# Products of an identity and constants in four waits of TensorE ahead of the experts

**Profiler page.** The page is one execution under the profiler, slowest core; times in us unless marked ns, Lnnn a source line. Parts: engine busy times, 40 slices in busy tenths (PEclk is TensorE's granted clock), DMA queues, the critical chain, the costliest instruction groups (busy, mean ns, idle before and its releaser), DMA issues.

```text
span 1256.1 us, 18555 instructions
## 1 busy us (share of the span) xinstructions
PE 1073.2 (85%) x7700; PEld 596.6 (47%) x7700; DVE 614.1 (49%) x1035; ACT 381.7 (30%) x728; POOL 119.9 (10%) x91
## 2 busy tenths in 40 slices
PE   7999999999998988888998999996289999976400
PEld 4444444444445777666774445564244444432100
DVE  2131493460004978688797678522622232222197
ACT  0000220210003665565465465532021221211042
POOL 0021000100001000010100001010010000000174
PEclk9999979999999999899998999997589999988755
DMA  7281101001100000000007100054449998699262
GB/s 240 83 312 47 34 17 35 16 0 34 50 1 2 3 2 3 2 3 2 3 3 287 65 17 18 34 218 150 181 163 368 346 357 325 243 372 370 98 232 110
DMA packets 54439, 152.21 MB, mean 121 GB/s; under 512 B 8108, under 2 KB 32973, under 8 KB 47693
## 3 DMA queue, kind: packets, MB, share of 16 engines
q1 hardware_dynamic: 49164, 132.05, 28.5%
q0 software_dynamic: 5184, 18.88, 4.1%
HBM read 123.91 MB, written 27.00 MB: 120 GB/s over the span
## 4 chain that ended last, share of the span: by engine, by line
PE 66%; DVE 22%; DMA 5%; ACT 3%; issue 2%; SPq 1%; POOL 0%; POOLq 0%; DVEq 0%; ACTq 0%
PE pb L1416 23%; PE pb L1685 10%; PE pb L1626 8%; PE pb L1492 6%; PE pb L1411 4%; PE pb L1386 3%; DVE arena L1133 3%; DVE mixT L1342 2%; PE pz L1565 2%; PE pz L1386 2%; DVE arena L1375 2%; DMA mid<-in_moe_w_in 2%; DVE arena L1129 1%; PE pz L1549 1%; PE pb L1594 1%
## 5 line engine op out<-in xcount | busy, mean ns | idle before, releaser
L1416 PE MATMUL pb<-arena 128*128 128x512 f32 x672 | 291.9, 596 | 1.8 <-DVE arena L978 1.8
L1416 PEld LDWEIGHTS pb<-arena 128*128 128x128 f32 x672 | 127.9, 191 | 162.7 <-issue 161.6
L1492 PE MATMUL pb<-arena 64*64 64x64 f32 x2944 | 111.5, 226 | 14.8 <-DVE arena L1090 5.5
L1626 PE MATMUL pb<-mid,mixT 128*128 128x512 f32 x256 | 120.5, 606 | 1.3 <-DMA mid<-in_w_out 1.3
L1492 PEld LDWEIGHTS pb<-arena 64*64 64x64 f32 x2944 | 99.3, 139 | 34.7 <-issue 10.4
L1340 DVE TENSOR_SCALAR mixT<-mixT 128x256 f32<-128x256 f32 x20 | 5.9, 294 | 195.2 <-ACT mixT L906 195.2
L1685 PE MATMUL pb<-mid,mixT 128*128 128x512 f32 (+1 forms) x160 | 67.4, 636 | 13.4 <-DMA mid<-in_moe_w_in 6.7
L740 ACT ACTIVATE mid<-pb 128x512 f32<-128x512 f32 x26 | 15.5, 597 | 185.2 <-PE pb L1416 185.2
L1386 PE MATMUL pb<-cst,arena 128*128 128x128 f32 x352 | 60.5, 288 | 9.6 <-POOL arena L686 6.7
L1626 PEld LDWEIGHTS pb<-mid,mixT 128*128 128x128 f32 x256 | 46.2, 194 | 46.4 <-issue 45.7
L807 ACT ACTIVATE arena<-pb 128x512 f32<-128x512 f32 (+3 forms) x96 | 46.4, 483 | 55.2 <-PE pb L1386 55.0
(11 more groups left out here) (242 smaller groups left out, 1596.6 us busy)
## 6 DMA issues: line engine op xcount, KB each, us to landing
mid<-in_moe_w_in SPq DMA_DIRECT2D x10, 2048.0 KB, 12.6
arena<-in_w_in SPq DMA_DIRECT2D x21, 512.0 KB, 3.9
vt<-in_moe_w_in SPq DMA_DIRECT2D x5, 2048.0 KB, 12.2
arena<-in_moe_w_in SPq DMA_DIRECT2D x5, 2048.0 KB, 12.3
mid<-in_moe_w_down SPq DMA_DIRECT2D x10, 1024.0 KB, 9.6
y_d<-mixT SPq DMA_DIRECT2D x20, 512.0 KB, 6.5
arena<-in_moe_w_down SPq DMA_DIRECT2D x9, 1024.0 KB, 7.1
qk<-in_moe_w_in SPq DMA_DIRECT2D x8, 1024.0 KB, 12.3
```

Of the source, the lines that this page charges most:

```text
L1416: last = MM(o, wring[:, t % 4, k, :], xT[:, k, half * 512:(half + 1) * 512], start=k == 0, stop=k == KD - 1)
L1492: mm = MM(o[hs, q, :], lhs, rhs, start=first, stop=final)
L1626: last = MM(bank[6 + c], mixT[:, k, i * P:(i + 1) * P], wout[k][:, c * 512:(c + 1) * 512], start=n == 0, stop=n == 7)
```

**Old kernel.**

- time, median of 3 (lowest, highest): 1256.6 us (1253.85, 1259.67)
- profiled execution: its own time, its span: 1258.11 us, 1256.1 us
- TensorE busy, mean granted clock: 1073.2 us (85%), 0.927
- wait ahead of the last turn of x1, ended by GpSimd: 6.7 us, to 869.65
- wait ahead of the counts, ended by VectorE: 8.0 us, to 884.35
- wait ahead of the slot sums, ended by VectorE: 12.2 us, to 897.73
- wait ahead of the first gathered rows, ended by their DMA: 5.3 us, to 910.07
- a turn of x1 one tile earlier (858.48): 1.07 us

**Computes.**

```python
def grouped_moe(x, router_w, router_b, w_in, w_down):
    ...
    affinity = jax.nn.sigmoid((xf @ router_w).astype(jnp.float32))
    select = affinity + router_b.astype(jnp.float32)
    grouped = select.reshape(-1, N_EXPERT_GROUPS, EXPERTS_PER_GROUP)
    group_score = lax.top_k(grouped, TOP_K)[0].sum(-1)
    best_group = jnp.argmax(group_score, axis=-1)
    ...
    for e in range(N_EXPERTS):
        gu = xf @ w_in[e]
        h = jax.nn.silu(gu[:, :D_EXPERT]) * gu[:, D_EXPERT:]
        out = out + combine[:, e:e + 1] * (h @ w_down[e]).astype(jnp.float32)
    return out.reshape(b, s, d).astype(x.dtype)

def reference(...):
    ...
        mixed = jnp.concatenate([y_sb, y_da, y_sc, y_rw], axis=-1) @ w_out[l]
        x = layer_norm(DEEPNORM_ALPHA * x + mixed, ln_gain[l, 0], ln_bias[l, 0])
        ffn = grouped_moe(x, router_w, router_b, moe_w_in[l], moe_w_down[l])
        x = layer_norm(DEEPNORM_ALPHA * x + ffn, ln_gain[l, 1], ln_bias[l, 1])
```

**Modification.** A helper issues n products of the identity with 512 columns of the constants, into a PSUM bank (bank[3]) that is not read before other products overwrite it. It is called with 6, 8, 13 and 5 ahead of the four waits of the table.

```diff
+        IDLE = [6, 8, 13, 5]
...
+            def idle_products(n):
+
+                for _ in range(n):
+                    MM(bank[3], C(IDENT), cst[:, 0:4, :].rearrange("p a c -> p (a c)"), start=True, stop=True)
+
             def turn_x1(i):
+                if i == NT - 1:
+                    idle_products(IDLE[0])
                 pe.wait_ge(S["x1_ready"], i + 1)
...
+            idle_products(IDLE[1])
             pe.wait_ge(S["route_sel"], 1)
             selm = rt[:, 256:384]
             pe.wait_ge(S["rl_ev"], NT)
             MM(bank[0][:, 0:NT * NE], C(SU), selm, start=True, stop=True)
...
+            idle_products(IDLE[2])
             for s in range(2):
                 pe.wait_ge(S["slot_hot"], s + 1)
...
             last.then_inc(S["slot_sum"], 1)
+            idle_products(IDLE[3])
```

**Effect.** Run time went down by 0.52%.

The median of 11 executions is 1246.59 us (1243.28 to 1251.24), against 1253.91 us (1248.39 to 1259.67) for the kernel before, 11 executions on the same chips. The ratio is 0.9948, 95% interval 0.9927 to 0.9969: faster by 0.52%, or 6.5 us of 1254 (3.9 to 9.2).

What follows compares the result with a forecast made beforehand. The prediction took TensorE to be bound by four waits the change leaves alone and by pieces between them at 1.2 GHz. The pieces' terms sum to -10.5 us, with 2 us taken off for doubt: 1248 us, range 1242 to 1256.

Steps and rivals of the forecast that it cites:

- The most likely outcome: Whole kernel: faster than the kernel before by over 0.5%, chance 0.77; within 0.5% 0.16, slower by over 0.5% 0.07.
- What bounds the stretch: Last output tile to experts: TensorE waits four times (6.7, 8.0, 12.2, 5.3 us); only the 1.2 GHz pieces between can speed up.
- The pieces at full clock: Between the waits: router product -1.7 us, x1 turn -0.9, gathered-row turns -1.8, counts about -0.6, first up product -2.1.
- The slot sums: Short products after the third wait: 7.04 us to about 3.7 at full clock, -3.4 us.
- The doubt about the clock: Clock may fall in the slot sums; the 5 products behind take up to 8.8 us, delaying gathered rows up to 3.5.
- The second wait: Ahead of the counts, 8.0 us: eight wide products take 7.0 us at full clock, ending about 1 us inside it.
- The sum: All pieces between the waits and the first up product at full clock: -10.5 us, all on the chain.
- The allowance of 2 us: Taken off the -10.5 us gain in case the clock falls in the slot sums and the gathered rows come late.
- The first experts: Experts behind the chain: claimed to follow TensorE and shift whole.
- The way to end slower: Clock does not hold from the first wait on; products take 10.5, 14, 23 and 8.8 us: +24 us, 1281 us.

**Why the prediction was right, and where its terms were off.**

The prediction was 1248 us in a range of 1242 to 1256, and faster; the kernel takes 1246.59 us, and is 0.52% faster than the kernel before. The forecast gain was 8.5 us (10.5 less 2) from 1256.6 us, the median of 3 executions; the measured one is 6.5 us (3.9 to 9.2) from 1253.91, the median of 11. So the time came within 1.4 us in part by luck, as the start was 2.7 us lower. The most likely outcome, faster by over 0.5%, came by 0.02%, and the interval of 0.31 to 0.73% doesn't settle it.

Beside the change six variants of it were profiled: products of 16 columns in all four waits; the first three calls alone; the last call alone, with three products; three products in place of five in the last call; three wide products more, spread among the slot sums; and a fifth call of three products in the wait for the first gate. The stretch meant below goes from the start of the first wait to the turn of the first block's hidden rows: 64.8 us before, 57.6 with the change.

**What bounds the stretch: right.** Between the last output tile and the experts TensorE works in short pieces between four waits for VectorE, GpSimd and a DMA, and all the pieces ran at 1.2 GHz, as the clock had fallen in the first wait. The main cause of the gain is that wide products in the waits keep or bring back 2.4 GHz for those pieces. The same four calls with products of 16 columns, which filled the waits too, all but 3.1 us of the first and at most 1.3 us of each other, left the granted clock at 0.50 and the slot sums at 7.03 us, and the kernel at 0.9982 (0.9958 to 1.0007) of the time before; with products of 512 columns the slot sums took 4.98 us, the last router product 1.96 in place of 3.59, and the kernel 0.9948. The Trainium skill, "TensorE: Matmul & The Clock Gate", in "What's actually happening", says that the gated clock is the default state and that activity releases it. The traces agree for the products of 512 columns; with those of 16 columns TensorE was busy for 10.00 of 10 us, and the clock stayed at 0.50.

**The pieces at full clock: right.** The last turn of x1 gave 0.9 us as forecast. The two turns of gathered rows and the first up product together gave 3.87 us against 3.9 forecast. The last router product gave 1.6 against 1.7, but in two of the five kernels that have the first three calls (the change, and the variants with no last call, a shorter one, products among the slot sums and a fifth call) the clock fell ahead of it and it gave nothing (3.60 us).

**The slot sums: the term that was mis-sized.** The forecast was 7.04 to 3.7 us, put down as 3.4 us of gain. They took 4.98, 5.07, 5.34 and 4.92 us in the four of those five kernels with nothing wide among them, as the clock fell 2.2 to 2.7 us after they began. With a wide product behind each four of them, save the last four, the clock held through all, in the one trace of that kernel. The pace at full clock was right, and so was nearly the time that it would give: the sums are two halves of 16 records, and the second can't start before VectorE has it ready, 1.93 us behind the first (892.87 less 890.94), and 16 records take about 1.85 us, as the router's 16 do, so 3.8 us in all (an estimate from these rows). Of the 1.3 us missing from the term, then, about 1.2 is the fall.

**The doubt about the clock: right in kind.** The prediction named this fall and took 2 us off, for the five products of the last wait running late at half speed by up to 3.5 us. They were late by 1.2 us: they took 6.8 us in a wait that had been 5.3, and the gathered rows' turn began 6.5 us behind the slot sums, against 5.3 before and 5.2 with three products in place of five.

**The second wait: missed.** The prediction let the eight products of the second wait, the one ahead of the counts, end inside it at full clock. But in each of the five kernels the clock fell once around the last router product, behind two short waits and narrow pieces. The eight products took 8.7 to 10.1 us in place of 7.0, and the counts started 0.4 to 0.5 us late, in one run 1.8 us (9.80 us behind the router product against 7.97).

**The sum.** -10.5 us at full clock became -7.2 in the trace of the change: 1.3 less from the slot sums, 1.2 from the late last call, 0.5 from the late second call, and 0.3 of small change in the router product and the counts. The allowance of 2 us stood for 3.3, of which it named only the first two parts.

**The first experts: missed.** Behind the 3.5 us wait for the first gate the clock can fall as well; from the turn of the first block's hidden rows to its down product it then takes 9.8 us and not 8.1, with the change mostly in the second up product (8.7 and not 7.0). It did so in five of the seven kernels without products in that wait, also in the one with narrow products, so it explains the difference between two traces (-7.2 became -5.5 us) better than that between two kernels. With three products in that wait it took 8.1 us; since two kernels without them took that too, one trace doesn't show that they did it.

**The way to end slower: did not come.** It needed products at half clock from the first wait on, +24 us. The six of the first wait follow straight on busy work, at full clock, and ended 1.4 us inside it in each of the five kernels that have them; the 13 of the third took 11.3 us each time, at full clock throughout.

**What stays open.** When the clock falls differs between executions of the same code. The Trainium skill, "TensorE: Matmul & The Clock Gate", in "What's actually happening", says that the watching of TensorE runs freely and doesn't start with the kernel, so that the point of change varies from run to run. The traces agree as far as they go: the last router product took 1.96 us in three kernels and 3.60 in two, by identical code up to there. How the 6.5 us divide over the four calls is known only to a microsecond or two: with the last call left out the ratio was 0.9963 (0.9934 to 0.9992), with it alone and three products 0.9963 (0.9943 to 0.9983).

**What to carry to other kernels.**

Where TensorE has only short pieces between waits for other engines, look at the granted clock of the pieces: if it is 0.50, products of 512 columns that nobody reads, ahead of the waits, can make the pieces up to twice as fast, as they did here, without touching the waits. Size each call by the shortest wait it may meet, and leave room for a clock that has fallen, since a product that outlasts the wait delays the chain. Don't take the busy share for the clock: here products of 16 columns neither held nor raised it, and in the layer's own products of 32 columns it fell, although the engine showed as busy.

**What the runs showed of the hardware.**

- A TensorE that is busy without pause does not get the clock by that alone. In the run with narrow products it was busy for 10.00 of 10 us with 47 records, most of 16 columns, and the granted clock stayed 0.50. Earlier in that run the clock fell near 861.8, two microseconds into an unbroken run of such products and 1.5 us before it ended.
- In the changed kernel the clock fell from 1.00 to 0.50 in the middle of 32 records of 32 columns that followed each other without a gap. In the one trace with three products of 512 columns spread among them it stayed at 1.00.
- The seventh tile's router product ended between 856.6 and 864.5 us in eight traces in which the code up to there is the same. A comparison of two spans from one profile each can be off by as much; a stretch measured from a point just ahead of the change is not.
